# Expanding weights to bf16 once in DRAM, and re-planning the order of work on TensorE, in a two-layer hybrid decoder on eight cores

## The diff under test

Four things. (1) New DRAM tensors hold weights in bf16. Piece 0 loads layer 0's feed-forward weights as before, and SyncE's queue stores each slot back to DRAM; pieces 1 to 8 read bf16 from there on SyncE's queue. Layer 1's weights (input, output and feed-forward) are converted DRAM to DRAM by GpSimd's queue during layer 0. (2) The planned times come from a walk over TensorE's own steps, repeated until the stage times settle, instead of fixed stage times. (3) A matmul of the second feed-forward product waits for the squares of its own 128 hidden rows, not for the last of all eight. (4) State blocks 2 to 5 of the sampled group go to four quarters of `xB[1]`, so that each of the six has a place of its own.

```diff
+def plan_units():
+    steps = sorted((due(gg, f), d) for gg in range(1, NN) for f, d in pe_steps(gg))
+    at, n, times, ends = FT[0], 0, {}, []
+    steps = [x for x in steps if x[0] >= FT[0]]
+    for p in range(NP):
+        for u, d in UNIT_US[p]:
+            while n < len(steps) and steps[n][0] <= at:
+                at += steps[n][1]
+                n += 1
+            times[(p,) + u] = (at, at + d)
+            at += d
+        ends.append(at)
+    return times, ends
...
+for _ in range(12):
+    UNITS, ends_ = plan_units()
+    for p_ in range(NP):
+        FT[p_ + 1] = 0.5 * (FT[p_ + 1] + ends_[p_])
+        STAGE[p_] = FT[p_ + 1] - FT[p_]
+    set_windows()
...
+        def sslot(s):
+            return tg[:, s, :] if s < 2 else xB[1][:, (s - 2) * 256:(s - 1) * 256]
...
 # pe_ff, second product
-                        h.wait_ge(*at("a_sq", (p, q, 1, 7, len(splits(p)) - 1)))
                         for k in range(8):
+                            if hf == 0 and t in (0, whole):
+                                h.wait_ge(*at("a_sq", (p, q, 1, k, 0 if t == 0 else 1)))
...
 # act_mixer, state blocks
-                    if s >= 2:
-                        h.wait_ge(*at("d_so%d" % (s % 2), (l, s - 2)))
+                    if s == 2:
+                        h.wait_ge(*at("d_x1s1", gg - 1))
...
 # pool_weights
-            for p in range(NP):
+            for p in (0,):
...
+            for i in range(2):
+                yield FT[1] + 10.0 * i
+                h.dma_start(out=wib[:, :, c0:c0 + DIN // 2], in_=w_in[1, :, c0:c0 + DIN // 2]...)
+            yield FT[1] + 25.0
+            h.dma_start(out=wob, in_=w_out[1]...)
+            for q in range(4):
+                for b in range(2):
+                    yield FT[1] + 40.0 + 50.0 * (q * 2 + b)
+                    h.dma_start(out=w1b[1, 2 * q + b]..., in_=w_ff1[1, :, c0:c0 + 512]...)
+                    for i in (2 * b, 2 * b + 1):
+                        yield FT[1] + 57.0 + 50.0 * (q * 2 + b) + 16.0 * (i % 2)
+                        h.dma_start(out=w2b[1, 4 * q + i]..., in_=w_ff2[1, r0:r0 + 256, :]...)
...
+        def sp_weights(h):
+            for q in range(4):                        # piece 0: store what was loaded
+                for b in range(2):
+                    h.wait_ge(*at("d_w1_%d" % b, (0, q)))
+                    h.dma_start(out=w1b[0, 2 * q + b], in_=W1[b][:]...)
+                for i in range(4):
+                    h.wait_ge(*at("d_w2_%d" % (u % NW2), u))
+                    h.dma_start(out=w2b[0, u], in_=W2[u % NW2][:]...)
+            for p in range(1, NP):                    # pieces 1 to 8: bf16 from DRAM
+                for q in range(4):
+                    for b in range(2):
+                        yield UNITS[key][1] + 1.5
+                        h.wait_ge(*at("e_f1", key))
+                        h.dma_start(out=W1[b][:]..., in_=w1b[l, 2 * q + b])
+                    for i in range(4):
+                        yield UNITS[key][1] + 1.0
+                        h.wait_ge(*at("e_f2", key))
+                        h.dma_start(out=W2[u % NW2][:]..., in_=w2b[l, 4 * q + i])
```

More of the change, by code:

```diff
@@ L93, with set_windows @@
     FT.append(FT[-1] + s_)
[L94 to L105, removed]
+WINDOW = {}
+def set_windows():
+    WINDOW[0] = (0.0, 62.0)
+    WINDOW[1] = (38.0, 72.0)
+    WINDOW[2] = (86.0, FT[1] - 88.0)
+    for p in range(2, NP):
+        a, w = FT[p - 1], STAGE[p - 1]
+        gs = [PIECES[p][0] * NG + g for g in PIECES[p][1]]
+        if len(gs) == 3:
+            fr = [(-0.02, 0.44), (0.36, 0.43), (0.73, 0.25)]
+        elif gs[-1] % NG == LS:
+            fr = [(-0.02, 0.62), (0.55, 0.41)]
+        else:
+            fr = [(-0.02, 0.56), (0.46, 0.52)]
+        for g, (u, v) in zip(gs, fr):
+            WINDOW[g] = (a + u * w, v * w)
+set_windows()
 PIECE_OF = {}
@@ L136, in splits, with unit_us @@
     return [(0, n)] if n <= 512 else [(0, n // 2), (n // 2, n // 2)]
-def ff_units(p):
+def unit_us(p):
     units = []
@@ L149, in ff_units, with pe_steps @@
                 units.append(((q, 2, t, hf), 8.0 * 512 / 2230))
[L150 to L156, removed]
+    return units
+def pe_steps(gg):
+    n, nt = cols(gg) / 256.0, tiles(gg)
+    st = [(0.05 + 0.015 * i, 0.5) for i in range(nt)]
+    st += [(f, 1.94 * n) for f in (0.09, 0.12, 0.16, 0.19, 0.23, 0.35, 0.39)]
+    st += [(0.28 + 0.03 * i, 1.87) for i in range(nt)]
+    st += [(0.47, 0.35 * n), (0.49, 0.35 * n), (0.68, 3.0 * n)]
+    st += [(0.79 + 0.06 * i + 0.03 * hf, 1.87) for i in range(nt) for hf in range(2)]
+    st += [(0.92 + 0.05 * i, 0.5) for i in range(nt)]
+    if nt == 1:
+        st += [(0.5 + 0.02 * s, 0.6) for s in range(6)]
+    return st
+def plan_units():
[11 more added lines that the diff above has]
+    return times, ends
 UNITS = {}
 UNIT_NO = {}
+UNIT_US = [[(u, d) for u, d in unit_us(p)] for p in range(NP)]
+for _ in range(12):
[3 more added lines that the diff above has]
+        STAGE[p_] = FT[p_ + 1] - FT[p_]
+    set_windows()
+UNITS, ends_ = plan_units()
 for p_ in range(NP):
-    for u_, a_, b_ in ff_units(p_):
-        UNIT_NO[(p_,) + u_] = len(UNITS)
-        UNITS[(p_,) + u_] = (a_, b_)
+    for u_, _ in UNIT_US[p_]:
+        UNIT_NO[(p_,) + u_] = len(UNIT_NO)
 UNIT_LIST = list(UNITS)
@@ L219, in build_nc @@
     gs_d = nc.dram_tensor("gs_d", [L, 128, 960], F32).ap()
+    w1b = nc.dram_tensor("w1b", [L, 8, 128, 4096], BF16).ap()
+    w2b = nc.dram_tensor("w2b", [L, 16, 128, 2048], BF16).ap()
+    wib = nc.dram_tensor("wib", [128, 8, DIN], BF16).ap()
+    wob = nc.dram_tensor("wob", [128, 8, D], BF16).ap()
     cx_d = nc.dram_tensor("cx_d", [L, 128, 64], F32).ap()
@@ L419, in pe_mixer @@
                     h.wait_ge(*at("a_t1", (gg, nt - 1)))
-                    h.wait_ge(*at("d_win0", l))
+                    h.wait_ge(*at("d_win0" if l == 0 else "d_vin0", l))
                 if name == "zc":
-                    h.wait_ge(*at("d_win1", l))
+                    h.wait_ge(*at("d_win1" if l == 0 else "d_vin1", l))
                 claim(h, b, free, gg)
@@ L428, in pe_mixer @@
                 yield due(gg, 0.28 + 0.03 * i)
-                h.wait_ge(*at("d_win2", l))
+                h.wait_ge(*at("d_win2" if l == 0 else "d_vin2", l))
                 b = (7, 4)[i]
@@ L436, in pe_mixer @@
                 yield due(gg, 0.35 + 0.04 * j)
-                h.wait_ge(*at("d_win3", l))
+                h.wait_ge(*at("d_win3" if l == 0 else "d_vin3", l))
                 b = (5, 7)[j]
@@ L493, in pe_mixer @@
                     h.wait_ge(*at("v_yb", gg))
-                    h.wait_ge(*at("d_wout", l))
+                    h.wait_ge(*at("d_wout" if l == 0 else "d_vout", l))
                     for k in range(8):
@@ L513, in pe_ff @@
             nt = len(ptiles(p))
+            whole = splits(p)[0][1] // 128 if len(splits(p)) > 1 else 0
             for q in range(4):
@@ L522, in pe_ff @@
                                 h.wait_ge(*at("a_t2", (gg, i)))
-                        h.wait_ge(*at("d_w1_%d" % (j // 4), (p, q)))
+                        h.wait_ge(*at("d_%s1_%d" % ("w" if p == 0 else "v", j // 4), (p, q)))
                         claim(h, b, "a_rl", key)
@@ L534, in pe_ff @@
                         claim(h, b, "v_f2", key)
-                        h.wait_ge(*at("a_sq", (p, q, 1, 7, len(splits(p)) - 1)))
                         for k in range(8):
+                            if hf == 0 and t in (0, whole):
+                                h.wait_ge(*at("a_sq", (p, q, 1, k, 0 if t == 0 else 1)))
                             if t == 0 and hf == 0 and k % 2 == 0:
                                 u = (p * 4 + q) * 4 + k // 2
-                                h.wait_ge(*at("d_w2_%d" % (u % NW2), u))
+                                h.wait_ge(*at("d_%s2_%d" % ("w" if p == 0 else "v", u % NW2), u))
                             ins = h.matmul(ps[b][:], lhsT=ab[:, k, t * 128:(t + 1) * 128], rhs=w2slot(p, q, k)[:, hf * 512:(hf + 1) * 512],
@@ L617, in act_mixer @@
             if g == 0 and l > 0:
-                h.wait_ge(*at("d_so0", (l - 1, 4)))
-                h.wait_ge(*at("d_so1", (l - 1, 5)))
+                h.wait_ge(*at("d_so0", (l - 1, 0)))
+                h.wait_ge(*at("d_so1", (l - 1, 1)))
             h.activation(out=tg[:, :, :n], in_=ps[7][:, 0:2 * n].rearrange("p (c t) -> p c t", c=2), func=AF.Tanh,
@@ L654, in act_mixer @@
                         h.wait_ge(*at("v_glu", gg))
-                    if s >= 2:
-                        h.wait_ge(*at("d_so%d" % (s % 2), (l, s - 2)))
+                    if s == 2:
+                        h.wait_ge(*at("d_x1s1", gg - 1))
                     r = 96 if s < 5 else 32
-                    h.activation(out=tg[0:r, s % 2, :], in_=ps[7 if s == 5 else 6 + s % 2][0:r, 0:256], func=AF.Copy,
+                    o = sslot(s)[0:r, :]
+                    h.activation(out=o, in_=ps[7 if s == 5 else 6 + s % 2][0:r, 0:256], func=AF.Copy,
```

(82 more changed lines are left out.)

## The program it belongs to

```python
for l in range(2):                                    # D_MODEL 1024, D_FF 4096
    h = rmsnorm(x, norm1_g[l])
    z = h @ w_in[l]                                   # 1024 x 2304, cut in seven
    u, v = gelu(za_u), layernorm(gelu(za_v), ...)
    ya = u * (tril(a_ws) @ v + a_bias)                # in chunks of 128 positions, 8 heads
    glu = zb_a * sigmoid(zb_g)
    xb = concat(state_conv_b, glu)                    # 30 rows of history
    yb = silu(layernorm(causal_dwconv(xb, 31 taps) + b_conv_b))
    xc = concat(state_conv_c, zc_c * zc_x)            # 2 rows of history
    yc = zc_b * causal_dwconv(xc, 3 taps)
    x = x + concat(ya, yb, yc) @ w_out[l]             # 1024 x 1024
    x = x + square(relu(rmsnorm(x, norm2_g[l]) @ w_ff1[l])) @ w_ff2[l]
y = rmsnorm(x, norm_f_g)
# outputs also: the last 30 rows of xb and the last 2 of xc per sequence, and v of the sampled rows
```

## The kernel as it stood

| | before |
|---|---|
| median of 2 runs | 1800.66 us (1800.15 to 1801.16) |
| profiled execution | 1803.89 us, span of its slowest core 1802.3 us |
| spans of the 8 cores | 1778.7 to 1802.3 us |
| TensorE (PE) busy | 1514.8 us, 84% of the span |
| VectorE, ScalarE, GpSimd busy | 983.9, 633.8, 306.2 us |
| granted TensorE clock | 0.934 of full speed, mean of the slowest core |
| share of DMA engines' time: GpSimd's queue, hardware queue | 64.8% (164.90 MB), 17.7% (101.89 MB) |

### Profiler output for the unedited kernel

The page is one execution under the profiler, slowest core; times in us unless marked ns, Lnnn a source line. Parts: engine busy times, 40 slices in busy tenths (PEclk is TensorE's granted clock), DMA queues, the critical chain, the costliest instruction groups (busy, mean ns, idle before and its releaser), DMA issues.

```text
span 1802.3 us, 28394 instructions; the slowest of 8 cores (1778.7 to 1802.3 us)
## 1 busy us (share of the span) xinstructions
PE 1514.8 (84%) x8680; PEld 831.6 (46%) x8680; DVE 983.9 (55%) x2066; ACT 633.8 (35%) x1169; POOL 306.2 (17%) x498
## 2 busy tenths in 40 slices
PE   4787889899989999775688898979899789848997
PEld 2454545454545454433345444535454435424554
DVE  1875838383747475623448374846565657553222
ACT  1243342434242524232143424342434333415223
POOL 3201221111111111211111111121111211112110
PEclk8698999999999999987799999999999899979999
DMA  9978999768976989899887987778778955865963
GB/s 172 199 180 124 151 200 197 133 98 178 182 125 100 196 144 171 139 184 215 143 148 116 201 164 130 96 153 185 119 116 154 203 93 81 155 109 144 174 96 94
DMA packets 159867, 268.61 MB, mean 149 GB/s; under 512 B 8166, under 2 KB 96234, under 8 KB 159722
## 3 DMA queue, kind: packets, MB, share of 16 engines
q0 software_dynamic: 124768, 164.90, 64.8%
q1 hardware_dynamic: 34954, 101.89, 17.7%
HBM read 392.27 MB, written 39.39 MB: 239 GB/s over the span
## 4 chain that ended last, share of the span: by engine, by line
PE 60%; DMA 12%; issue 10%; DVE 8%; ACT 6%; SPq 1%; POOL 1%; DVEq 0%; ACTq 0%; another core or an unknown queue 0%; POOLq 0%
PE ps L540 21%; PE ps L526 16%; PE ps L413 9%; PE ps L496 7%; DMA W<-w_ff 5%; DVE acc L885 4%; PE ps L433 3%; DMA ncb_s<-tg 2%; DMA xA<-x_d 2%; DMA xF<-a_ws 2%; PE ps L483 1%; ACT ab L703 1%; DMA Greg<-gs_d 1%; PE ps L486 1%; ACT ab L715 1%
## 5 line engine op out<-in xcount | busy, mean ns | idle before, releaser
L540 PE MATMUL ps<-W,ab 128*128 128x512 bf16 x2176 | 510.2, 387 | 63.8 <-ACT ab L703 44.6
L885 DVE SCALAR_TENSOR_TENSOR acc<-Greg,cA,acc 128x256 f32<-128x256 f32 (+1 forms) x1080 | 445.1, 466 | 3.5 <-DVE CX L809 2.8
L540 PEld LDWEIGHTS ps<-W,ab 128*128 128x128 bf16 x2176 | 212.0, 99 | 324.0 <-issue 96.8
L951 DVE TENSOR_TENSOR xF<-ps,xF 128x512 f32<-128x512 f32 x272 | 185.3, 686 | 219.6 <-PE ps L540 218.2
L526 PE MATMUL ps<-h2A,W 128*128 128x320 bf16 (+3 forms) x1536 | 271.4, 332 | 26.0 <-DMA W<-w_ff 23.4
L715 ACT ACTIVATE ab<-ps 128x512 bf16<-128x512 f32 (+3 forms) x320 | 169.7, 531 | 343.6 <-PE ps L526 343.1
L413 PE MATMUL ps<-hT,Win 128*128 128x256 bf16 (+1 forms) x2016 | 236.3, 273 | 24.0 <-ACT hT L602 11.4
L526 PE MATMUL ps<-h2B,W 128*128 128x512 bf16 x1024 | 244.8, 390 | 2.9 <-DMA W<-w_ff 2.2
L413 PEld LDWEIGHTS ps<-hT,Win 128*128 128x128 bf16 x2016 | 192.5, 100 | 72.1 <-issue 30.1
L526 PEld LDWEIGHTS ps<-h2A,W 128*128 128x128 bf16 x1536 | 151.0, 99 | 127.7 <-issue 37.6
L703 ACT ACTIVATE ab<-ab 128x512 bf16<-128x512 bf16 (+3 forms) x320 | 175.5, 560 | 0.1
(11 more groups left out here) (125 smaller groups left out, 1001.5 us busy)
## 6 DMA issues: line engine op xcount, KB each, us to landing
W<-w_ff POOLq DMA_DIRECT2D x72, 1024.0 KB, 13.9
W<-w_ff POOLq DMA_DIRECT2D x144, 512.0 KB, 11.7
x_d<-xB SPq DMA_DIRECT2D x34, 512.0 KB, 5.2
xF<-x_d SPq DMA_DIRECT2D x34, 512.0 KB, 12.4
xA<-xin SPq DMA_DIRECT2D x17, 512.0 KB, 11.2
xB<-xin SPq DMA_DIRECT2D x17, 512.0 KB, 10.8
x_d<-xF SPq DMA_DIRECT2D x17, 512.0 KB, 7.8
xA<-x_d SPq DMA_DIRECT2D x17, 512.0 KB, 16.4
```

Of the source, the lines that this page charges most:

```text
L540: ins = h.matmul(ps[b][:], lhsT=ab[:, k, t * 128:(t + 1) * 128], rhs=w2slot(p, q, k)[:, hf * 512:(hf + 1) * 512], start=k == 0, stop=k == 7)
L885: ins = h.scalar_tensor_tensor(out=acc[:, c, :n], in0=gsrc(gg, c, k), scalar=bcw(l, k, c), in1=acc[:, c, :n], op0=ALU.mult, op1=ALU.add)
L951: h.tensor_tensor(out=s, in0=ps[unit_bank(key)][:], in1=s, op=ALU.add).then_inc(*tick("v_f2", key))
```

## Forecast, written ahead of the run

TensorE, busy 1514.8 of 1802.3 us, was taken to bound the kernel. From 1801 us, 93 us of gains (squares 33, weights 32, state places 18, clock 10) and 20 us of cost gave 1728 us, range 1675 to 1780.

## On the chip

Run time stayed within half a per cent, down by 0.39%.

The changed kernel takes 1797.62 us (median of 35 runs) beside 1804.35 us for the kernel before on the same chips. The ratio of the two is 0.9961, 95% interval 0.9949 to 0.9973: faster by 0.4%, about 7 us, where 1728 us were forecast. In some runs of either kernel the cores of one half of the chip got a lower clock and the run took longer; ratios leave such runs out and medians do not, so a ratio and the quotient of two medians can differ.

What follows compares the result with a forecast made beforehand.

Steps and rivals of the forecast that it cites:

- the charge for the start: Storing layer 0's 16.8 MB back costs about 53 us of all DMA engines; part hides, so 20 us charged.
- The sentence on the other side: First two stages: saturated DMA and SyncE's queue, waiting for slots, lose 100 us, ending at 1808 us; no chance of its own.
- The squares: Second feed-forward product: awaiting squares by chunk gains 33 us of the 44.6 us TensorE waits for the last square.
- The state places: State transposes: six places remove nearly all of TensorE's 19.3 us wait for `tg`, a gain of 18 us.
- The weights and the clock: Feed-forward weight stalls, mostly around the layer change: non-converting transfers off GpSimd's queue gain 32 us; TensorE's clock recovering, 10 us.
- The order: The new order of planned times across the kernel: given nothing either way, neither gain nor cost.

## Afterwards

### Why the prediction was wrong

The forecast was 1728 us (1675 to 1780): 93 us of gains, 20 us of cost. The kernel takes 1797.62 us beside 1804.35, a ratio of 0.9961. The gains were there, 106 us behind the start of piece 2 (75 with the old order of work); the cost was 102 us, five times what was charged.

**What moved the time.** From the start of piece 2 to the end the changed kernel gains 106 us on the kernel before. It begins that stretch 102 us late. The main cause of the outcome is this delay, made by the work that puts the weights into DRAM and by the place it has in the order, in three parts (times of the slowest cores):

- *39 us before piece 0: a queue that stands still.* SyncE's queue is served in the order of the program. The first six store-backs were planned at 12 and 14 us, but their weights landed from 86 us on, and from 60 to 112 us the queue did nothing but wait for them and issue them. The loads of the next activations behind them came at 113 us instead of 57, ScalarE waited 31.0 us for them, TensorE 31.6 us for ScalarE. The DMA engines were as full in these 52 us as before (0.97 and 0.96), so it is the order in the queue that differs. With only the planned time of these stores moved behind the first activations, piece 0 starts at 128 us instead of 163 (124 in the kernel before) and the kernel takes 1766.87 us (ratio 0.9812).
- *35 us in piece 0: the store-back itself.* Piece 0 takes 165 us from its start to that of piece 1, before 130; TensorE waits 39.1 us for weights in it, before 1.8. With the first stores late it still takes 167 us; with no stores at all, and layer 0 read from the f32 inputs as before, it takes 134 us. How much of this is the traffic and how much the wait of a slot for its own store before it is loaded again was not separated: a 512 KB load landed after 28.7 us instead of 15.9, and GpSimd's waits for a store were 15.6 us in two places in this piece.
- *28 us in piece 1: the conversions of layer 1.* GpSimd's queue converts 13.1 MB there for 52.4% of the DMA engines' time, the engines are at 0.97, and a 512 KB load lands after 18.3 us, where it takes 6.2 us in piece 5, in which nothing is converted. With the first stores late and the conversions moved a stage later, piece 1 takes 177 us, but pieces 2, 3 and 4 grow by 24, 14 and 18 us and the kernel is slower than with the first stores late alone (0.9887 against 0.9812).

The size of the delay also hangs on the new order: with the old fixed times and all else changed, the kernel is 71 us late at the start of piece 2 and not 102, and gains 75 us behind it and not 106. The three parts are then 30, 20 and 21 us.

**The step that failed** is the charge for the start: "Part of it hides; I charge 20 us", where 102 us were lost. It had two faults. It priced only the store-back's traffic, 53 us of all engines' time in stretches at a share of 0.87 and 0.97, and then guessed that most of it hides; in piece 0 it did not. And it left two items out of the sum: the standing queue, 39 us, and the conversions of layer 1, 28 us in piece 1, which the diff starts right behind piece 0. By an estimate from the rates before, the conversions are no extra work in total: 23.6 MB at the 139 GB/s that the converting queue showed are about 170 us of all engines, and each piece whose 16.8 MB come unconverted saves some 68 us. But 13.1 of these 23.6 MB fall into one piece, and that piece is stretched wherever it stands; spreading them evenly was not run.

The sentence on the other side, 100 us lost at the start and 1808 us at the end, had the size right, and it was held for unlikely. Of its mechanism, SyncE's queue holding back the activations and the conversions filling the DMA engines in the second stage were right. But the queue stood still for weights that had not landed, not for slots that were not free, and in the first stage the engines were hardly fuller than before: 0.97 against 0.96 from 60 to 112 us, and 0.90 against 0.94 in piece 0.

**The squares**, each matmul of the second product waiting only for those of its own 128 hidden rows, were right: 33 us forecast, 32 us measured when this edit stood alone (1769.24 us, ratio 0.9824).

**The state places**, six places for the six state blocks, were overrated: 18 us forecast, about 10 measured alone (0.9946, between 2 and 17 us). The wait for the tile fell from 19.3 to 0.4 us, but at the change of layer the wait for feed-forward weights behind it grew from 21.5 to 29.5 us. Two waits in a row for things that run in parallel are not two gains.

**The weights and the clock** (32 and 10 us forecast) were not run alone; what the traces show fits their sum. TensorE waits 40.0 us for feed-forward weights behind the start of piece 2 before (439 us to the end), and 4.1 us after (541 us to the end). It shows at the change of layer: 22 us lay between the last matmul of piece 3 and the first of piece 4 before (806.2 to 828.1 us) and 0.2 us after (895.8 to 896.0), and from 809 to 976 us the granted clock was 0.95 where it had been 0.85. Pieces 3 and 4 together take 390 us before, 387 with the squares alone, 386 with the state places alone, 338 in the changed kernel and 353 in it with the old order. So some 30 to 45 us, by this estimate, are left for the bf16 loads and the clock behind them. Elsewhere they gave little: piece 5 takes 187 us before, 179 with the squares alone and 177 with the whole change.

**The order**, given nothing either way, was worth nothing in sum: 1798.38 us with the old plan (0.9973) beside 0.9961. What it loses up to the start of piece 2 it wins behind it.

**The rival that the kernel itself suggests**, not storing back, is worse: with layer 0 read in f32 as before and layer 1 converted meanwhile the kernel takes 1851.47 us (1.0283), as piece 1 grows from 213 to 259 us.

### What to carry to other kernels

A transfer that waits for something late holds everything behind it in its queue (here from 60 to 112 us): place it where its wait is already over, and read the queue's own waits and timeline, not only the DMA share, whose mean over 115 us hid here that the engines were full for half of them. Work that prepares for later is paid for where it stands: if the DMA engines there are at 0.85 to 0.97 already, sum all of it piece by piece, stores and conversions alike, before a gain elsewhere is counted. Try the parts of a change one by one: here one small edit, the wait for the squares, brought 32 us and the whole change 7.

### What was not expected of the hardware

- The transfers that convert took far more engine time per byte written than the plain ones, into SBUF and into DRAM alike. Loads with conversion moved 16.78 MB in 66.4% of 184 us before (439 to 623 us), 137 GB/s of full engine time, and conversions from DRAM to DRAM 13.11 MB in 52.4% of 213 us, 117 GB/s, with the engines at 0.97. In piece 5 after (1060 to 1237 us), plain transfers moved 25.68 MB in 40.8% of 177 us, 356 GB/s. The bytes are those written: what is read in f32 is twice as much (by the page of the kernel before, 392.27 MB were read from HBM and 268.61 MB moved). And the plain transfers came in larger packets, 4.4 KB in the mean (5886 packets) beside 1.3 KB (12672 packets). How much is conversion, how much the double reading and how much the packets was not separated. The row of the DMA queues in piece 5:

```profile
q1 hardware_dynamic: 5886, 25.68, 40.8%
```

- The Trainium skill's page "DMA: Bandwidth & Descriptors", section "SWDGE vs HWDGE vs iDMA", says that a cast during DMA has to be issued from GpSimd. In this kernel each converting transfer is on GpSimd's queue, before and after; the bf16 copies do not move conversions to another queue, they make them fewer (that queue wrote 164.90 MB before and 47.45 MB after).
- Halving the DMA share buys little by itself. From 0.80 to 0.49 of DMA share TensorE's pieces hardly shorten (184 us at 0.80 in piece 2 with the first stores late, 177 us at 0.49 in piece 1 with the conversions late as well); at 0.97 the same matmuls take 208 to 213 us.
